# Opening a two-model kernel by single feature blocks: column sums on TensorE and in two accumulators

## The chip, the cores and the metric

The kernel runs on one core of one Trainium2 chip. The metric is the device time of one execution in microseconds; the median of three executions before the change is 1331.28 us (1328.23 to 1331.76).

## The reference

Two small models run one after the other on 512 tokens of 1024 features: each has two layers, and each layer begins with a modulation. What matters here is the first layer of the first model, up to its first products:

```python
cond = jax.nn.silu(c)                          # c: 1024 numbers
mod = cond @ ada_w[l] + ada_b[l]               # 1024 x 3072
shift, scale, gate = jnp.split(mod, 3, axis=-1)
h = x * (1.0 + scale[:, None, :]) + shift[:, None, :]
proj = h @ w_in                                # split into u, v, z_a, x_b, z_b
```

All of it is float32. The kernel gets that accuracy from fp32r products: every operand is split into a high part (rounded to fp32r) and a low part (the rest), and each product is three products, high by low, low by high, high by high.

## The kernel before

The features stand on the partitions, in 8 blocks k of 128 (`x[:, k, :]` is 128 x 512). The "opening" is the part that computes shift, scale and h of layer 0, and at the same time the first products that use h: the values of two heads (`open_values(k)`, L1084: 4 token blocks, 3 products each, banks 0 to 3) and the first 256 columns of u (`open_u(k)`, L1098: 6 products, banks 4 and 5). So a feature block is worth 18 products of 128x512. After the opening TensorE goes on with `values` on the next weight tile without a pause.

The blocks come in five chunks, `OPEN = ((0, 1), (1, 2), (2, 4), (4, 6), (6, 8))` (L76). For a chunk c:

- SP (`open_chunk`, L950) loads the shift and scale columns of `ada_w` in two transfers (`ada_first`, rows of 512 B for a single block, of 1 KB for a pair), then x, two pieces of the values' weights and one of u's weights. All go through SP's one queue in the order of the program; the loads of the next tiles follow (`load_values`, L974, which waits for the low parts of four and of eight blocks).
- Chunk 0's shift and scale are made by TensorE (L1117): 16 one-column products with `ada_first` as the weights and a column of cond as the moving operand, each two instructions. Wide products on constants (`keep_busy`, L1056) stand before and behind them.
- For chunks 1 to 4 VectorE sums over the 8 input blocks (`open_piece`, L2299): one multiply (L2304) and seven multiply-adds (L2306) into one accumulator, shift and scale apart. Each instruction waits for the one before it (`link`, L753). TensorE then sums over the partitions with a column of ones (`open_sums`, L1071; L1080), between `open_values` and `open_u` of the last block of the chunk before.
- VectorE adds the biases (`open_columns`, L2290; L2295, L2296) for the chunk.
- ScalarE makes the high parts of the weights (L1798, L1800) and of h (L1804); GpSimd makes h unrounded (`tmp`, L2716) and the low parts of the weights (L2720, L2724); VectorE makes the low part of h (`h_low`, L2270; L2274).
- `open_values(k)` waits for h's low part of block k, `open_u(k)` for the low part of u's weights. Ahead of block 7 stands one product on `ws` (L1129), which waits for a memset that VectorE does behind its last `h_low` (L2331 to L2332).

In each engine's stream the order is the order of the text; there is no planner in the opening.

Of the kernel before, what the change touches and what calls it, by code (L numbers as in the profile page):

```python
# [18 lines left out]
F32 = mybir.dt.float32  # L19
F32R = mybir.dt.float32r  # L20
I32 = mybir.dt.int32
ALU = mybir.AluOpType
# [53 lines left out]
OPEN = ((0, 1), (1, 2), (2, 4), (4, 6), (6, 8))  # L76
# [333 lines left out]
def build(nc, wt, adat, colst, matst, rmatst, xt, pos, wst, bst, poolt, decayt, rot, out):  # L410
# [17 lines left out]
    with ExitStack() as ctx:  # L428
# [6 lines left out]
        def place(name, shape, dt, offset=None):  # L435
# [3 lines left out]
            if offset is None:  # L439
# [64 lines left out]
        ada_first = [[place(f"ada_first{c}{e}", [P, SEC, P * (k1 - k0)], F32, o) for e, o in enumerate(at2)]  # L504
                     for c, ((k0, k1), at2) in enumerate(zip(OPEN, (
                         (area, area + 4 * KB), (area + 8 * KB, area + 12 * KB), (area + 16 * KB, area + 24 * KB),
                         (area + 32 * KB, ada_at), (area, area + 8 * KB))))]
# [107 lines left out]
        x_landed = [sem(f"x_landed{i}") for i in range(len(OPEN))]  # L615
# [10 lines left out]
        ada_first_landed = [sem(f"ada_first_landed{i}") for i in range(2 * len(OPEN))]  # L626
        open_landed = [sem(f"open_landed{i}") for i in range(len(OPEN))]
# [19 lines left out]
        first_cols = sem("first_cols")  # L647
# [300 lines left out]
        def _(sp):  # L948
            sp.dma_start(cols[:], colst).then_inc(cols_in, 16)
            def open_chunk(c):  # L950

                k0, k1 = OPEN[c]
                n = k1 - k0
                for e in range(2):
                    if c == 4 and e == 0:
                        sp.wait_ge(first_full, 1)
                    elif c == 4:
                        sp.wait_ge(open_acc, 2)
                    src = adat[SEC * e:SEC * e + SEC, :, P * k0:P * k1].rearrange("i p d -> p i d")
                    sp.dma_start(ada_first[c][e][:], src).then_inc(ada_first_landed[2 * c + e], 16)  # L960
                sp.dma_start(x[:, k0:k1, :], xt[:, k0:k1, :]).then_inc(x_landed[c], 16)
                bf, at0 = k_slot(k0)
                both = w_raw[bf][:, at0.start:at0.start + 512 * n].rearrange("p (k d) -> p k d", k=n)
                for h in range(2):
                    src = wt[h, :, HD * k0:HD * k1].rearrange("p (k d) -> p k d", k=n)
                    sp.dma_start(both[:, :, HD * h:HD * h + HD], src).then_inc(open_landed[c], 16)
                sp.dma_start(w_raw[wb[FIRST - 1]][:, HD * k0:HD * k1], wt[GH, :, HD * k0:HD * k1]).then_inc(open_landed[c], 16)

            for c in range(len(OPEN)):
                open_chunk(c)  # L970
                if c == 0:
                    sp.dma_start(mats[:], matst).then_inc(const_in, 16)
# [32 lines left out]
            def pieces(T):  # L1005

                for q in PIECES_WITH.get(T, ()):
                    if q >= 2 * SEC + 2:
                        sp.wait_ge(ada_done, pieces_summed(q - 1))
                    elif q == 2 * SEC:  # L1010
                        sp.wait_ge(open_acc, 2 * (len(OPEN) - 1))
# [37 lines left out]
        def _(pe):  # L1049
# [21 lines left out]
            def open_sums(c):  # L1071

                k0, k1 = OPEN[c]
                n = k1 - k0
                pe.wait_ge(const_in, 16)
                for e in range(2):
                    pe.wait_ge(open_acc, 2 * (c - 1) + e + 1)
                    for j in range(n):
                        at0 = 2 * P * e + P * j
                        ins = pe.matmul(bank[:, 6 + c % 2, n * e + j:n * e + j + 1], acc[:, c % 2, at0:at0 + P],  # L1080
                                        ones[:, 0:1], start=True, stop=True)
                ins.then_inc(first_full, 1)

            def open_values(k):  # L1084
# [24 lines left out]
            def opening():  # L1109
# [4 lines left out]
                for e in range(2):  # L1114
                    pe.wait_ge(ada_first_landed[e], 16)
                    for i in range(SEC):
                        ins = pe.matmul(bank[:, 6, e:e + 1], ada_first[0][e][:, i, :], cond[:, i:i + 1],  # L1117
                                        start=i == 0, stop=i == SEC - 1, skip_group_check=True)
                ins.then_inc(first_full, 1)
                keep_busy(4)  # L1120
                for c, (k0, k1) in enumerate(OPEN):
                    for k in range(k0, k1):
                        open_values(k)
                        if k == k1 - 1 and c + 1 < len(OPEN):
                            open_sums(c + 1)
                        open_u(k)
                        if k == DC - 2:
                            pe.wait_ge(ws_done, 1)
                            pe.matmul(bank[:, 7, :], ones, ws[:].rearrange("p h t -> p (h t)"), start=True,  # L1129
                                      stop=True).then_inc(rows_full, 1)  # L1130
# [514 lines left out]
        def _(act):  # L1645
# [143 lines left out]
            def opening():  # L1789
# [3 lines left out]
                for c, (k0, k1) in enumerate(OPEN):  # L1793
                    n = k1 - k0
                    act.wait_ge(open_landed[c], 48)
                    bf, w = k_slot(k0)
                    w = slice(w.start, w.start + 512 * n)
                    act.activation(w_hi[bf][:, w], w_raw[bf][:, w], ACT.Copy).then_inc(open_hi, 1)  # L1798
                    bf, w = wb[FIRST - 1], slice(HD * k0, HD * k1)
                    act.activation(w_hi[bf][:, w], w_raw[bf][:, w], ACT.Copy).then_inc(open_hi, 1)  # L1800
                    act.wait_ge(first_cols, c + 1)
                    act.wait_ge(x_landed[c], 16)
                    for k in range(k0, k1):
                        act.activation(h_hi[:, k, :], x[:, k, :], ACT.Identity, scale=h_scale[:, 0, k:k + 1],  # L1804
                                       bias=h_shift[:, 0, k:k + 1]).then_inc(h_hi_done, 1)
# [186 lines left out]
        def _(dve):  # L1992
# [15 lines left out]
            def ada_piece(q):  # L2008
# [9 lines left out]
                if k == 0:  # L2018
# [3 lines left out]
                    else:  # L2022
                        dve.wait_ge(first_full, len(OPEN))
# [266 lines left out]
            def open_columns(c):  # L2290

                k0, k1 = OPEN[c]
                n, bk = k1 - k0, 6 + c % 2
                dve.wait_ge(first_full, c + 1)
                dve.tensor_tensor(h_shift[:, 0, k0:k1], bank[:, bk, 0:n], col("ada_b", k0, n), ALU.add)  # L2295
                dve.scalar_tensor_tensor(h_scale[:, 0, k0:k1], bank[:, bk, n:2 * n], 1.0, col("ada_b", DC + k0, n),  # L2296
                                         ALU.add, ALU.add).then_inc(first_cols, 1)

            def open_piece(c, e):  # L2299

                k0, k1 = OPEN[c]
                to = acc[:, c % 2, 2 * P * e:2 * P * e + P * (k1 - k0)]
                dve.wait_ge(ada_first_landed[2 * c + e], 16)
                link(dve.tensor_scalar(to, ada_first[c][e][:, 0, :], cond[:, 0:1], None, ALU.mult))  # L2304
                for i in range(1, SEC):
                    ins = dve.scalar_tensor_tensor(to, ada_first[c][e][:, i, :], cond[:, i:i + 1], to, ALU.mult,  # L2306
                                                   ALU.add)
                    if i < SEC - 1:
                        link(ins)
                ins.then_inc(open_acc, 1)  # L2310

            def opening():

                dve.wait_ge(cond_done, 1)
                dve.tensor_scalar(eps_ln[:], col("eps", 0), 1.0 / ALPHA ** 2, None, ALU.mult)
# [5 lines left out]
                for c, (k0, k1) in enumerate(OPEN):  # L2321
                    if c > 0:
                        open_piece(c, 0)
                        if k0 - OPEN[c - 1][0] == 2:
                            h_low(k0 - 1)
                        open_piece(c, 1)
                    open_columns(c)
                    h_low(k0)
                h_low(DC - 1)
# [354 lines left out]
        def _(pool):  # L2684
# [23 lines left out]
            def opening():  # L2708

                for c, (k0, k1) in enumerate(OPEN):  # L2710
                    for k in range(k0, k1):
                        pool.wait_ge(first_cols, c + 1)
                        pool.wait_ge(x_landed[c], 16)
                        if k >= 2:
                            pool.wait_ge(h_lo_done, k - 1)
# [219 lines left out]
```

## Time and profile before

| | |
|---|---|
| median of three executions | 1331.28 us |
| profiled execution | 1326.56 us |
| its span, first to last instruction | 1324.7 us |
| mean granted TensorE clock | 0.993 |
| busy: TensorE, VectorE, ScalarE, GpSimd | 97%, 72%, 44%, 28% |
| moved by DMA | 155.16 MB, 117 GB/s over the span |

Times in the profile are counted from the span's start. A row of a timeline gives the start, the length, the engine, the line and operation with its operands, how many instructions are merged, and in brackets how long the engine stood idle ahead of it and who released it. The opening takes the first 75 us; it is where most of TensorE's idle 3% lies.

### The profile page before, as it was taken

To read this page: it belongs to the slowest core of one execution; us is meant where nothing else is said; L and a number is where in the kernel's file an instruction comes from. 1 tells how busy PE (TensorE), PEld (TensorE's weight loads), DVE (VectorE), ACT (ScalarE), POOL (GpSimd) and SP (SyncE) were. 2 spreads that over 40 slices of the span, in tenths; PEclk is the share of its full clock that TensorE was granted. 3 is DMA by queue.
4 is the path that set the end of the run, shared out by engine and by line. 5 is a ranking of instruction groups with operands and counts; after the bars stand their busy time and mean duration, and the time that the engine had idled before them with its cause. 6 is when DMAs were issued, how large, how long until landed. Compare 5 with 4: busy or idle time off the path is not lost.

```text
span 1324.7 us, 17699 instructions
## 1 busy us (share of the span) xinstructions
PE 1290.8 (97%) x6666; PEld 1095.2 (83%) x6666; DVE 957.2 (72%) x1468; ACT 581.6 (44%) x896; POOL 374.2 (28%) x278
## 2 busy tenths in 40 slices
PE   7799999999999999999999999999999999999997
PEld 5588888778897888888888978888888988888887
DVE  6777664786777668888768888777685577786664
ACT  1233322331254336666522486753452477734441
POOL 1410110045630004556434221122114312221122
PEclk8899999999999999999999999999999999999999
DMA  9446666636626731102144211223523111212111
GB/s 319 161 159 191 191 193 193 185 100 212 211 64 187 221 93 41 41 21 81 51 141 159 112 64 64 68 76 98 163 90 127 65 65 64 84 59 81 64 64 64
DMA packets 47652, 155.16 MB, mean 117 GB/s; under 512 B 6992, under 2 KB 23760, under 8 KB 36944
## 3 DMA queue, kind: packets, MB, share of 16 engines
q1 hardware_dynamic: 47568, 154.04, 37.0%
q8 instruction: 53, 0.87, 0.3%
q14 instruction: 31, 0.25, 0.1%
HBM read 151.92 MB, written 2.10 MB: 116 GB/s over the span
## 4 chain that ended last, share of the span: by engine, by line
PE 80%; DVE 7%; issue 6%; ACT 2%; POOL 2%; DMA 1%; SPq 1%; DVEq 0%; POOLq 0%; ACTq 0%
PE bank L1052 23%; PE bank L1054 22%; PE bank L1053 22%; PE bank L1436 2%; PE bank L1421 1%; PE bank L1440 1%; PE bank L1309 1%; DVE keep L2601 1%; PE bank L1612 1%; ACT w_hi L1659 1%; PE bank L1639 1%; PE bank L1637 1%; DMA x<-xt 1%; PE bank L1409 1%; PE bank L1408 1%
## 5 line engine op out<-in xcount | busy, mean ns | idle before, releaser
L1052 PE MATMUL bank<-h_lo,w_hi 128*128 128x512 f32 (+1 forms) x1048 | 401.2, 383 | 3.0 <-DVE w_lo L1999 2.2
L1054 PE MATMUL bank<-h_hi,w_hi 128*128 128x512 f32 (+1 forms) x1048 | 396.2, 378 | 0.0
L1053 PE MATMUL bank<-h_hi,w_lo 128*128 128x512 f32 (+1 forms) x1048 | 396.0, 378 | 0.0
L1999 DVE TENSOR_TENSOR w_lo<-w_raw,w_hi 128x2048 fp32r<-128x2048 f32 (+2 forms) x88 | 199.9, 2271 | 74.5 <-ACT w_hi L1659 74.4
L1052 PEld LDWEIGHTS bank<-h_lo,w_hi 128*128 128x128 f32 x1048 | 197.2, 188 | 40.1 <-issue 2.5
L1054 PEld LDWEIGHTS bank<-h_hi,w_hi 128*128 128x128 f32 x1048 | 197.1, 188 | 37.2
L1053 PEld LDWEIGHTS bank<-h_hi,w_lo 128*128 128x128 f32 x1048 | 197.3, 188 | 35.7 <-issue 0.5
L1659 ACT ACTIVATE w_hi<-w_raw 128x2048 fp32r<-128x2048 f32 (+2 forms) x87 | 159.3, 1831 | 91.6 <-PE bank L1054 86.2
L2027 DVE SCALAR_TENSOR_TENSOR acc<-ada_raw,cond_four,acc 128x1024 f32<-128x1024 f32 x62 | 88.6, 1428 | 3.3
L1787 ACT ACTIVATE tmp<-bank 128x512 f32<-128x512 f32 x48 | 28.6, 597 | 83.5 <-PE bank L1054 82.3
L2601 DVE TENSOR_TENSOR_SCAN keep<-keep,rmats 128x127 f32<-128x127 f32 (+2 forms) x64 | 57.9, 944 | 1.0
L2744 POOL TENSOR_TENSOR beta<-beta,mats 128x256 f32<-128x256 f32 (+1 forms) x40 | 41.4, 1060 | 58.7 <-ACT beta L1958 58.7
L1052 PE MATMUL bank<-mixc_lo,w_hi 128*128 128x512 f32 (+1 forms) x144 | 53.7, 373 | 0.0
L1054 PE MATMUL bank<-mixc_hi,w_hi 128*128 128x512 f32 (+1 forms) x144 | 52.6, 365 | 0.0
L1053 PE MATMUL bank<-mixc_hi,w_lo 128*128 128x512 f32 (+1 forms) x144 | 52.6, 365 | 0.0
L2702 POOL TENSOR_TENSOR sum<-sum,sqr 128x512 f32<-128x512 f32 x22 | 46.8, 2129 | 1.7
L2815 POOL TENSOR_TENSOR rope_t<-qr_f,sin 32x512 f32<-32x512 f32 x28 | 38.0, 1357 | 31.2 <-ACT qr_f L1930 28.8
L2689 POOL TENSOR_SCALAR mixc_hi<-sz 128x512 fp32r<-128x512 f32 x16 | 23.8, 1490 | 68.7 <-DVE sz L2435 68.7
L2769 POOL TENSOR_TENSOR mixf<-o_sum,ag 128x512 f32<-128x512 f32 x8 | 10.4, 1296 | 114.6 <-DVE o_sum L2656 114.6
L2701 POOL TENSOR_TENSOR sqr<-x 128x512 f32<-128x512 f32 x22 | 36.4, 1657 | 14.3 <-DVE x L2137 13.1
L2689 POOL TENSOR_SCALAR mixa_hi<-park 128x512 fp32r<-128x512 f32 x8 | 11.9, 1491 | 99.2 <-DVE park L2100 99.2
L2689 POOL TENSOR_SCALAR mixb_hi<-park 128x512 fp32r<-128x512 f32 x6 | 12.4, 2089 | 91.1 <-PE bank L1054 91.1
(367 smaller groups left out, 2697.7 us busy)
## 6 DMA issues: line engine op xcount, KB each, us to landing
w_raw<-wt SPq DMA_DIRECT2D x78, 1024.0 KB, 5.3
ada_raw<-adat SPq DMA_DIRECT2D x256, 128.0 KB, 3.0
ada_raw<-adat SPq DMA_DIRECT2D x32, 256.0 KB, 5.7
ada_first<-adat SPq DMA_DIRECT2D x6, 1024.0 KB, 10.3
w_raw<-wt SPq DMA_DIRECT2D x8, 640.0 KB, 3.9
spare_raw<-wt SPq DMA_DIRECT2D x3, 1024.0 KB, 5.1
ada_first<-adat SPq DMA_DIRECT2D x4, 512.0 KB, 6.0
w_raw<-wt SPq DMA_DIRECT2D x4, 512.0 KB, 5.3
```

Source lines behind the costliest of these rows:

```text
L1052: pe.matmul(dst, ah, bl, start=start, stop=False, skip_group_check=True)
L1053: pe.matmul(dst, al, bh, start=False, stop=False, skip_group_check=True)
L1054: return pe.matmul(dst, ah, bh, start=False, stop=stop, skip_group_check=True)
L1659: act.activation(w_hi[wb[T]][:, 0:n], w_raw[wb[T]][:, 0:n], ACT.Copy).then_inc(w_hi_done, 1)
L1999: dve.tensor_tensor(w_lo[wb[T]][:, 0:n], w_raw[wb[T]][:, 0:n], f(w_hi[wb[T]][:, 0:n]), ALU.subtract).then_inc(w_lo_done, 1)
L2027: dve.scalar_tensor_tensor(acc[:, g % 2, :], src, c, acc[:, g % 2, :], ALU.mult, ALU.add).then_inc(ada_done, 1)
L2601: ins = dve.tensor_tensor_scan(k, k, floor, 1.0, ALU.mult, ALU.max)
L2689: return pool.tensor_scalar(dst, src, 1.0, None, ALU.mult)
L2701: link(pool.tensor_tensor(sqr[:], x[:, n, :], x[:, n, :], ALU.mult))
L2702: ins = pool.tensor_tensor(sum2[:], sum2[:], sqr[:], ALU.add)
L2744: pool.tensor_tensor(blocks, blocks, strict.unsqueeze(1).broadcast_to([P, len(at), P]), ALU.mult).then_inc(seen_done, 1)
L2815: pool.tensor_tensor(rope_t[to, :], qr_f[of, :], sin1[of, :], ALU.mult).then_inc(qr_turned, 1)
```

## The change

The opening goes by single blocks. One transfer brings shift and scale of a block (rows of 512 B), and SP asks for `ada_first` one block ahead of x and the weights. Shift and scale of blocks 0, 1 and 2 (`DIRECT`) are made on TensorE by 16 one-column products each; those of block 1 stand ahead of all other products, those of block 2 behind block 0's. For blocks 3 to 7 (`SUMMED`) VectorE sums shift and scale together (256 wide), even input blocks in one accumulator and odd ones in another, so that an instruction waits for the last but one (`behind=1`); TensorE's sums over partitions move into the middle of `open_values` of the block before. ScalarE adds the biases and also makes h unrounded; VectorE makes all low parts; GpSimd has nothing of this left.

```diff
-OPEN = ((0, 1), (1, 2), (2, 4), (4, 6), (6, 8))
+DIRECT = (0, 1, 2)
+SUMMED = tuple(k for k in range(8) if k not in DIRECT)
...
-            def link(ins):
+            def link(ins, behind=0):
                 count[0] += 1
                 ins.then_inc(in_order[name], 1)
-                eng.wait_ge(in_order[name], count[0])
+                if count[0] > behind:
+                    eng.wait_ge(in_order[name], count[0] - behind)
...
+            def open_ada(k):
+                if k >= DC - 2:
+                    sp.wait_ge(first_full, k - (DC - 2) + 1)
+                src = adat[0:2 * SEC, :, P * k:P * k + P].rearrange("i p d -> p i d")
+                sp.dma_start(ada_first[k][:].rearrange("p e i d -> p (e i) d"), src).then_inc(ada_first_landed[k], 16)
...
+            open_ada(0)
+            open_block(0)
+            sp.dma_start(mats[:], matst).then_inc(const_in, 16)
+            open_ada(1)
+            for k in range(1, DC):
+                if k + 1 < DC:
+                    open_ada(k + 1)
+                open_block(k)
...
-                    pe.matmul(bank[:, 7, 0:NCOL - 1], cols[:, 0:P], cols[:, 0:NCOL - 1], start=True, stop=True)
+                    pe.matmul(bank[:, 5, 0:NCOL - 1], cols[:, 0:P], cols[:, 0:NCOL - 1], start=True, stop=True)
...
+            def open_columns(k):
+                bk = 7 - k % 2
+                if k in DIRECT:
+                    pe.wait_ge(ada_first_landed[k], 16)
+                    for e in range(2):
+                        for i in range(SEC):
+                            ins = pe.matmul(bank[:, bk, e:e + 1], ada_first[k][:, e, i, :], cond[:, i:i + 1],
+                                            start=i == 0, stop=i == SEC - 1, skip_group_check=True)
+                else:
+                    pe.wait_ge(const_in, 16)
+                    pe.wait_ge(open_acc, SUMMED.index(k) + 1)
+                    for e in range(2):
+                        ins = pe.matmul(bank[:, bk, e:e + 1], acc[:, k % 2, P * e:P * e + P], ones[:, 0:1],
+                                        start=True, stop=True)
                 ins.then_inc(first_full, 1)
...
                 for b in range(NB):
+                    if b == 2 and k + 1 in SUMMED:
+                        open_columns(k + 1)
...
+                open_columns(0)
                 keep_busy(4)
+                open_columns(1)
+                for k in range(DC):
+                    open_values(k)
+                    open_u(k)
+                    if k + 2 in DIRECT:
+                        open_columns(k + 2)
+                    if k == DC - 2:
+                        pe.wait_ge(ws_done, 1)
...
+                    act.wait_ge(first_full, k + 1)
+                    act.activation(shift, bank[:, bk, 0:1], ACT.Identity, bias=col("ada_b", k))
+                    link(act.activation(scale, bank[:, bk, 1:2], ACT.Identity, bias=mod[:, SEC + k:SEC + k + 1]))
+                    act.wait_ge(x_landed[k], 16)
+                    act.activation(h_hi[:, k, :], x[:, k, :], ACT.Identity, scale=scale,
+                                   bias=shift).then_inc(h_hi_done, 1)
+                    if k >= 2:
+                        act.wait_ge(h_lo_done, k - 1)
+                    act.activation(tmp[:, 2 + k % 2, :], x[:, k, :], ACT.Identity, scale=scale,
+                                   bias=shift).then_inc(h_v_done, 1)
...
+            def open_piece(k):
+                even, odd = acc[:, k % 2, 0:2 * P], acc[:, k % 2, 2 * P:4 * P]
+                dve.wait_ge(ada_first_landed[k], 16)
+                if k - 2 in SUMMED:
+                    dve.wait_ge(first_full, k - 1)
+                for i in range(SEC):
+                    to = (odd if i % 2 else even).rearrange("p (e d) -> p e d", e=2)
+                    src, c = ada_first[k][:, :, i, :], cond[:, i:i + 1]
+                    if i < 2:
+                        ins = dve.tensor_scalar(to, src, c, None, ALU.mult)
+                    else:
+                        ins = dve.scalar_tensor_tensor(to, src, c, to, ALU.mult, ALU.add)
+                    link(ins, int(i < SEC - 1))
+                dve.tensor_tensor(even, even, odd, ALU.add).then_inc(open_acc, 1)
+
+            def open_low(k):
+                bf, w = k_slot(k)
+                dve.wait_ge(open_hi, 2 * k + 1)
+                dve.tensor_tensor(w_lo[bf][:, w], w_raw[bf][:, w], f(w_hi[bf][:, w]), ALU.subtract).then_inc(open_lo, 1)
+                bf, w = wb[FIRST - 1], slice(HD * k, HD * k + HD)
+                dve.wait_ge(open_hi, 2 * k + 2)
+                dve.tensor_tensor(w_lo[bf][:, w], w_raw[bf][:, w], f(w_hi[bf][:, w]), ALU.subtract).then_inc(open_lo, 1)
+                h_low(k)
...
+                for k in range(DC):
+                    if k + 1 in SUMMED:
+                        open_piece(k + 1)
+                    open_low(k)
```

The POOL opening (L2710 to L2725) is removed; ahead of the loop VectorE writes 1 + the bias of scale into `mod` for ScalarE.

## Rows read from the trace of the kernel before

**Rows 1.** The page: busy us, share of the span and instructions of each engine.
```profile
PE 1290.8 (97%) x6666; PEld 1095.2 (83%) x6666; DVE 957.2 (72%) x1468; ACT 581.6 (44%) x896; POOL 374.2 (28%) x278
```
**Rows 2.** Windows of five microseconds.
```profile
core 0: us, PE busy (x) PEld busy (x) DVE busy (x) ACT busy (x) POOL busy (x), PEclk, DMA share, GB/s
...
10.00:15.00 5.00, 5.00 (x21) 4.88 (x20) 1.39 (x3) 0.86 (x2) 2.04 (x3) 1.00 1.13 323
...
25.00:30.00 5.00, 4.80 (x12) 3.79 (x13) 4.71 (x11) 1.58 (x2) 0.73 (x1) 0.53 1.10 353
...
55.00:60.00 5.00, 2.76 (x13) 1.96 (x12) 4.75 (x10) 0.00 (x0) 0.24 (x1) 1.00 0.00 0
```
**Rows 3.** Waits of the first 80 us: total us, times, longest.
```profile
ACT h_hi L1804 <- DVE h_scale L2296: 39.3, 5, 11.2
...
PE bank L1080 <- DVE acc L2306: 6.6, 5, 2.8
```
**Rows 4.** Timeline of VectorE in the opening and just behind it.
```profile
25.92 3.61 DVE L2306 SCALAR_TENSOR_TENSOR acc<-ada_first,cond,acc 128x256 f32<-128x256 f32 x7
29.45 0.35 DVE L2304 TENSOR_SCALAR acc<-ada_first,cond 128x256 f32<-128x256 f32 x1
...
48.67 0.16 DVE L2295 TENSOR_TENSOR h_shift<-bank,cols 128x2 f32<-128x2 f32 x1 [0.70 <-PE bank L1080]
...
52.34 5.27 DVE L2306 SCALAR_TENSOR_TENSOR acc<-ada_first,cond,acc 128x256 f32<-128x256 f32 x7
57.53 0.68 DVE L2274 TENSOR_TENSOR h_lo<-tmp,h_hi 128x512 fp32r<-128x512 f32 x1
...
62.82 0.16 DVE L2295 TENSOR_TENSOR h_shift<-bank,cols 128x2 f32<-128x2 f32 x1 [0.70 <-PE bank L1080]
...
73.79 0.74 DVE L2083 BATCH_NORM_STATS2 v_stats<-tmp 128x6 f32<-128x256 f32 x2
```
**Rows 5.** Timeline of TensorE in the opening.
```profile
5.63 6.96 PE L1117 MATMUL bank<-cond,ada_first 128*128 128x1 f32 x32 [0.49 <-DMA ada_first<-adat]
12.45 2.96 PE L1059 MATMUL bank<-cols 128*128 128x196 f32 x8
...
25.20 0.80 PE L1052 MATMUL bank<-w_lo,h_hi 128*128 128x512 f32 x1 [0.90 <-DVE h_lo L2274]
...
29.64 0.44 PE L1053 MATMUL bank<-w_hi,h_lo 128*128 128x512 f32 x1
...
33.49 1.02 PE L1080 MATMUL bank<-mats,acc 128*128 128x1 f32 x4 [2.84 <-DVE acc L2306]
...
46.99 0.50 PE L1080 MATMUL bank<-mats,acc 128*128 128x1 f32 x4
...
69.98 1.02 PE L1129 MATMUL bank<-ws,mats 128*128 128x512 f32 x2
...
71.07 0.39 PE L1053 MATMUL bank<-w_hi,h_lo 128*128 128x512 f32 x1
...
74.97 0.39 PE L1052 MATMUL bank<-w_lo,h_hi 128*128 128x512 f32 x1
```
**Rows 6.** Weight loads of two lines: ns min/median/max, first and last start.
```profile
L1117 PEld LDWEIGHTS bank<-cond,ada_first x32: 287/333/333, 5.6 to 12.2; 128*128 128x128 f32 x32
...
L1080 PEld LDWEIGHTS bank<-mats,acc x28: 186/190/338, 19.0 to 62.5; 128*128 128x128 f32 x28
```
**Rows 7.** The chain in order of time: start us, us, what.
```profile
88.73 1.78 PE bank L1492 x16
...
277.92 1.68 PE bank L1301 x16
```
**Rows 8.** Timeline of ScalarE around the opening's end.
```profile
63.08 1.53 ACT L1804 ACTIVATE h_hi<-x,h_shift,h_scale 128x512 fp32r<-128x512 f32 x2 [11.16 <-DVE h_scale L2296]
...
74.84 0.30 ACT L1826 ACTIVATE v_sd<-v_mv,cols 128x2 f32<-128x2 f32 x1 [1.21 <-DVE v_mv L2086]
```
**Rows 9.** Timeline of VectorE: the last norm of the first values.
```profile
85.68 0.74 DVE L2093 TENSOR_SCALAR vn<-tmp,v_mv,v_rs 128x256 f32<-128x256 f32 x2
```

More of the change, by code:

```diff
@@ L501, in build @@
         KB = 1024
[L504 to L507, printed above, removed]
+        ada_first = [place(f"ada_first{k}", [P, 2, SEC, P], F32, o)
+                     for k, o in enumerate((*(area + 8 * KB * i for i in range(5)), ada_at, area, area + 8 * KB))]
         vn = place("vn", [P, 2, NB, HD], F32, area)
@@ L614, in build @@
         const_in = sem("const_in")
-        x_landed = [sem(f"x_landed{i}") for i in range(len(OPEN))]
+        x_landed = [sem(f"x_landed{i}") for i in range(DC)]
         rmats_in = sem("rmats_in")
@@ L625, in build @@
         ada_landed = [sem(f"ada_landed{i}") for i in range(2)]
-        ada_first_landed = [sem(f"ada_first_landed{i}") for i in range(2 * len(OPEN))]
-        open_landed = [sem(f"open_landed{i}") for i in range(len(OPEN))]
+        ada_first_landed = [sem(f"ada_first_landed{i}") for i in range(DC)]
+        open_landed = [sem(f"open_landed{i}") for i in range(DC)]
+        bias_done = sem("bias_done")
         open_hi = sem("open_hi")
@@ new lines, in open_block @@
+            def open_block(k):
+                sp.dma_start(x[:, k, :], xt[:, k, :]).then_inc(x_landed[k], 16)
+                bf, at0 = k_slot(k)
+                for h in range(2):
+                    sp.dma_start(w_raw[bf][:, at0.start + HD * h:at0.start + HD * h + HD],
+                                 wt[h, :, HD * k:HD * k + HD]).then_inc(open_landed[k], 16)
+                sp.dma_start(w_raw[wb[FIRST - 1]][:, HD * k:HD * k + HD],
+                             wt[GH, :, HD * k:HD * k + HD]).then_inc(open_landed[k], 16)
@@ L1069, in _ @@
             layer = [0]
[L1071 to L1081, printed above, removed]
+            def open_columns(k):
[12 more added lines that the diff above has]
+                                        start=True, stop=True)
                 ins.then_inc(first_full, 1)
@@ L1113, in opening @@
                 pe.wait_ge(cond_done, 1)
[L1114 to L1119, printed above, removed]
-                keep_busy(4)
[L1121 to L1130, printed above, removed]
+                open_columns(0)
+                keep_busy(4)
+                open_columns(1)
[6 more added lines that the diff above has]
+                        pe.wait_ge(ws_done, 1)
+                        pe.matmul(bank[:, 7, :], ones, ws[:].rearrange("p h t -> p (h t)"), start=True,
+                                  stop=True).then_inc(rows_full, 1)
                 h_seen[0] = DC
@@ L1792, in opening @@
                 act.activation(cond[:], col("c", 0, 16), ACT.Silu).then_inc(cond_done, 1)
[L1793 to L1797, printed above, removed]
+                act.wait_ge(bias_done, 1)
+                for k in range(DC):
+                    act.wait_ge(open_landed[k], 48)
+                    bf, w = k_slot(k)
                     act.activation(w_hi[bf][:, w], w_raw[bf][:, w], ACT.Copy).then_inc(open_hi, 1)
-                    bf, w = wb[FIRST - 1], slice(HD * k0, HD * k1)
+                    bf, w = wb[FIRST - 1], slice(HD * k, HD * k + HD)
                     act.activation(w_hi[bf][:, w], w_raw[bf][:, w], ACT.Copy).then_inc(open_hi, 1)
[L1801 to L1805, printed above, removed]
+                    bk, shift, scale = 7 - k % 2, h_shift[:, 0, k:k + 1], h_scale[:, 0, k:k + 1]
+                    act.wait_ge(first_full, k + 1)
[8 more added lines that the diff above has]
+                                   bias=shift).then_inc(h_v_done, 1)
                 act.wait_ge(early_used, 1)
@@ L2299, in open_piece @@
[L2299 to L2310, printed above, removed]
+            def open_piece(k):
[12 more added lines that the diff above has]
+                dve.tensor_tensor(even, even, odd, ALU.add).then_inc(open_acc, 1)
@@ L2320, in opening @@
                             dve.tensor_copy(dst[n * e:n * e + n, :, i], src[n * i:n * i + n, :]).then_inc(cond_spread, 1)
[L2321 to L2329, printed above, removed]
+                for k in range(DC):
+                    if k + 1 in SUMMED:
+                        open_piece(k + 1)
+                    open_low(k)
                 dve.wait_ge(layer0_in, 32)
```

51 lines of the change are left out of this document (5 added, 46 removed).

## The prediction

> **What bounds the kernel now.** I read the page first: TensorE is busy 97% of the span [rows 1], so a change pays only where it idles or runs slowly. The windows show that place: the opening. At 25 to 30 us TensorE counts 4.80 of 5 us as busy, but at a granted clock of 0.53; at 55 to 60 us it has the full clock and is busy 2.76 of 5 us, with VectorE at 4.75 and no DMA [rows 2]. The waits name what is late: ScalarE waits 39.3 us for the scale columns, TensorE 6.6 us for `acc` [rows 3]. The timeline of VectorE has the beat: the columns of two chunks come at 48.67 and 62.82, 14.15 us apart, 7.1 us for a feature block [rows 4]. TensorE needs 18 products for a block: 17 starts from 71.07 to 74.97 give 0.229 each [rows 5], 4.1 us. So VectorE sets the end, and the opening's last product starts just ahead of 74.97; from there TensorE runs on. I work out the new place of that point.
>
> **Stage 1, up to block 2: TensorE's own work.** Chunk 0's sums start at 5.63, when the first of two transfers is there. Now one transfer brings both halves; the second 0.52 MB at 0.32 MB/us (10 to 15 us in [rows 2]) is 1.6 us: 7.3. The 32 instructions then take 12.45 - 5.63 = 6.8 us [rows 5]: 14.1. Four wide products, 2.96 us [rows 5]: 17.1. Then comes what is new on the path: block 1's 32 instructions, ahead of all products. Which level of TensorE's clock they meet decides. The first 32 have weight loads of 333 ns where later one-column products have 190 [rows 6]: that is the lower level (1.2 GHz), though the column of the windows says 1.00 there. The engine was busy without a break from 5.63, and it stayed low. Now it stays in such one-column work but for the 2.96 us, so I take the low price again: 6.8, to 23.9. Bounds: 3.4 (16 narrow instructions at the higher level, 2.4 GHz, take 1.68 [rows 7]) and 6.8.
>
> The Trainium skill ("TensorE: Matmul & The Clock Gate", section "What's actually happening") says that the default state is throttled and that activity releases it. Taken so, the first 6.8 us would have released the clock and block 1's sums would cost 3.4; [rows 6] do not agree, since all 32 loads stay at 333 but the first. That reading is a rival below.
>
> Block 0's 18 products: at the low level they come every 0.43 us; after products had resumed at 25.20 the level rose by 29.64, the first short one [rows 5], 4.4 us later. I take 5.5, as one case is no rule: 13 products low, 5 at 0.229: 23.9 + 5.5 + 1.2 = 30.6. Block 2's 32 instructions follow, at the high level 3.4: 34.0. Here the clock may fall again. It was high at 29.64 and is low again at 33.49, behind 2.84 us of wait (the four one-column instructions there take 1.02, those at 46.99 0.50 [rows 5]), and it held at 55 to 60 us with 2.24 us idle among wide products [rows 2]. One-column work did not raise it, so I take it that it does not hold it either. If the fall comes at the end of block 2's sums, block 1's first 13 products cost 0.2 more each: 2.6. If it comes at their start: 3.4 for the sums and 2.6 for products, 6.0. Without a fall 0. I take 2.6. Block 1's products end at 34.0 + 4.1 + 2.6 = 40.7.
>
> h of block 2 is ready before: from the end of the sums ScalarE makes shift and scale (two of 128x1; nearest is 128x2 in 0.30 [rows 8], I take 0.25 each and 0.1 for the link; bounds 0.16, VectorE's [rows 4], and 0.6 for both), h_hi and h unrounded (two in 1.53 [rows 8]), then VectorE h_lo 0.68 [rows 4]; 2.9 with handovers. 36.9.
>
> **Stage 2, blocks 3 to 7: VectorE's beat.** A block costs VectorE one piece and three low parts. The multiply-adds of 128x256 came every 3.61/7 = 0.516 with each waiting for the last [rows 4]. With the wait on the last but one, I take 0.40: two independent 128x256 reads (the norm's) take 0.74 in all, 0.33 apart [rows 4], and I add 0.07 for the third operand. Piece: two multiplies at 0.30 (0.35 long [rows 4]), six at 0.40, the last link 0.1, the add of the halves 0.42: 3.5. Low parts: 128x512 0.68 twice and 128x256 0.40; back to back 1.7. Beat 5.2, against 7.1. Bounds for the multiply-add: 0.33 (beat 4.8) and 0.75, the 5.27/7 with GpSimd at work beside it [rows 4] (beat 7.7); the change takes GpSimd's work away, so I stay near the lower end. The second loop gives 4.9: h_lo(k), 6 products 1.4, sums 0.5 [rows 5], ScalarE 2.2, h_lo 0.7, handovers. It takes over if pieces are cheaper than I think. TensorE's 4.1 + 0.5 for a block hides in either.
>
> Block 3: sums at 40.7 + 1.4 + 0.5 = 42.6, h_lo at 45.4 (VectorE, free since 36.9, has piece 4 and the weights' low parts done by 41.4). Blocks 4, 5, 6: 3 x 5.2, 61.0. Block 7 has no piece behind it: 4.9, 65.9. The product on `ws` waits for the memset behind h_lo: +0.4; then 0.46 and 18 products (69.98 to 74.97 is 4.99 in all [rows 5]): 71.3. Before, 74.97: 3.7 earlier.
>
> **Costed at nothing.** Rows of 512 B load at 0.30 to 0.32 MB/us, wider ones at 0.35 [rows 2]: 8.4 MB of `ada_first` and 5.5 MB of the rest take 28 + 16 us, so block 7 lands at about 47, 12 us ahead of its use; `ws` stands behind block 7 and 1 MB of weights on SP's queue, 51, 15 ahead. The two waits in `open_ada` (first_full 1 and 2, at 14 and 24) hold nothing: SP comes to them later. ScalarE has 3.3 us of work in a beat of 5.2. Behind the opening VectorE starts the norms some 1.7 us later against TensorE, as ScalarE's split of the next tile begins only behind its last h: the norm's last write ended at 86.42, TensorE's use started at 88.73 [rows 7, 9], so the cover is 2.3; I charge 0.1. Without it up to 1.7 is lost.
>
> Sum: 3.7 - 0.1 = 3.6 us. The profiled execution took 1326.56 (span 1324.7, and 1.9 around it), 4.7 below the median of the runs; I take the gain off the median: 1331.3 - 3.6 = 1327.7.
>
> **Rivals.**
> 1. The clock holds through block 2's sums: for it, 55 to 60 us at full clock with half the time idle. 2.6 more: 1325.1.
> 2. The released clock: block 1's sums at 3.4, block 0's products at the high level (13 x 0.2): 3.4 + 2.6 + 3.6 = 9.6, 1321.7. Against it [rows 6].
> 3. The clock falls at the start of block 2's sums: 6.0 instead of 2.6, gain 0.2: 1331.1.
> 4. Slower: the multiply-adds do not gain from the second accumulator and pay for the split 2 x 128 operands. The beat eats the 3.6 us in three blocks from 6.4 on, which is 0.55 an instruction; at 0.65 (between 0.516 and the 0.75 bound) the beat is 7.2, 6.0 lost: 1333.7; at 0.75 1335.2. Against it: the row with 0.75 is that with GpSimd's splits beside it.
> 5. The gain is kept in the opening but given back behind it, where the norms come late: 1.7 lost, 1329.4; against it the 2.3 of cover.
>
> **Chances.** Forecast 0.36, rival 1 0.27, rival 2 0.09, rival 3 0.12, rival 4 0.11, rival 5 0.05. About 0.3%, 4 us, is what a measurement can tell here. Faster by more: nearly all of 1 and 2 and a third of the forecast, 0.46; slower by more: the upper part of 4 and some of what I did not see, 0.11; the rest, 0.43, within. The range reaches from rival 2 to rival 4, 1321.5 to 1333.5; the forecast's own is 1325.5 to 1330.
>
> **What would show it.** Right: weight loads of 333 ns in block 1's sums, first wide product at about 24, columns of blocks 4 to 6 every 5.2 us, last opening product at 70 to 72, VectorE (not DMA) ahead of TensorE's waits there. Wrong: loads of 190 ns before 24 us; multiply-adds over 0.5 apart; TensorE waiting for a landing; idle at the spatial products.

## The result, and the profile after

The changed kernel takes 1319.56 us (median of five runs, 1316.24 to 1322.98); five runs of the kernel before beside it have a median of 1328.23 (1327.32 to 1331.76). The ratio is 0.9927 [0.9909, 0.9945]: faster by 7 to 12 us, where the prediction had 3.6 off 1331.28, 1327.7, and a range that ended at 1321.5. The profiled execution after has a span of 1318.4 us and took 1320.33.

First the page's line of TensorE, VectorE, ScalarE and GpSimd, the answer to [rows 1]:

```profile
PE 1296.2 (98%) x6722; PEld 1103.1 (84%) x6722; DVE 942.1 (71%) x1456; ACT 590.4 (45%) x926; POOL 347.6 (26%) x254
```

The windows of five microseconds, as [rows 2]:

```profile
core 0: us, PE busy (x) PEld busy (x) DVE busy (x) ACT busy (x) POOL busy (x), PEclk, DMA share, GB/s
...
10.00:15.00 5.00, 5.00 (x23) 5.00 (x24) 1.08 (x2) 0.63 (x4) 1.15 (x2) 1.00 1.16 291
...
25.00:30.00 5.00, 5.00 (x22) 4.08 (x21) 4.06 (x11) 1.63 (x4) 0.00 (x0) 1.00 1.13 319
30.00:35.00 5.00, 5.00 (x35) 4.57 (x35) 0.90 (x2) 1.88 (x5) 0.00 (x0) 0.89 1.13 316
35.00:40.00 5.00, 5.00 (x19) 4.04 (x18) 4.81 (x12) 0.89 (x3) 0.00 (x0) 0.77 1.13 315
...
45.00:50.00 5.00, 4.98 (x26) 3.85 (x24) 4.97 (x14) 2.77 (x6) 0.00 (x0) 1.00 1.03 332
```

From 10 us on TensorE's one wait in the opening is 0.40 us, ahead of the product on `ws` at 63.38; at 55 to 60 us it was busy for 2.76 of 5 before. At 45 to 50 us VectorE is full too (4.97): the two run almost level. The timeline of TensorE, as [rows 5]:

```profile
7.41 6.96 PE L1080 MATMUL bank<-cond,ada_first 128*128 128x1 f32 x32 [2.28 <-DMA ada_first<-adat]
14.22 2.96 PE L1061 MATMUL bank<-cols 128*128 128x196 f32 x8
16.98 6.83 PE L1080 MATMUL bank<-cond,ada_first 128*128 128x1 f32 x32
23.66 0.77 PE L1054 MATMUL bank<-w_lo,h_hi 128*128 128x512 f32 x1
...
27.15 0.40 PE L1056 MATMUL bank<-w_hi,h_hi 128*128 128x512 f32 x1
...
29.43 3.63 PE L1080 MATMUL bank<-cond,ada_first 128*128 128x1 f32 x32
...
33.71 0.49 PE L1054 MATMUL bank<-w_lo,h_hi 128*128 128x512 f32 x1
33.99 0.63 PE L1055 MATMUL bank<-w_hi,h_lo 128*128 128x512 f32 x1
...
37.36 0.39 PE L1054 MATMUL bank<-h_lo,first_hi 128*128 128x512 f32 x1
...
38.74 0.39 PE L1054 MATMUL bank<-w_lo,h_hi 128*128 128x512 f32 x1
...
43.45 0.50 PE L1054 MATMUL bank<-w_lo,h_hi 128*128 128x512 f32 x1
...
48.35 0.50 PE L1054 MATMUL bank<-w_lo,h_hi 128*128 128x512 f32 x1
...
63.38 1.13 PE L1132 MATMUL bank<-ws,mats 128*128 128x512 f32 x2 [0.40 <-DVE ws L2340]
...
68.44 0.39 PE L1054 MATMUL bank<-w_lo,h_hi 128*128 128x512 f32 x1
```

Of the 128x512 products, the wide ones, one of 0.63 is at the lower level of the clock, one of 0.39 at the higher. Block 0's products begin at 23.66, short ones at 27.15, 3.5 us later; block 2's sums take 29.43 to 32.91; the level falls at about 33.9 and is back at 37.36; block 2's products begin at 38.74, block 3's at 43.45, block 4's at 48.35, 4.90 apart. 68.44 is the first product behind the opening (74.97 before): 6.53 earlier. From there to the span's end it is 1318.4 - 68.44 = 1250.0 us; before, 1324.7 - 74.97 = 1249.7. So in these two profiles the whole gain lies in the opening.

In the kernel before the level had come up sooner. Two more rows of its TensorE timeline, the first products of block 0:

```profile
15.55 0.73 PE L1052 MATMUL bank<-w_lo,h_hi 128*128 128x512 f32 x1
16.12 0.40 PE L1053 MATMUL bank<-w_hi,h_lo 128*128 128x512 f32 x1
```

There the second product was short already, 0.6 us behind the first.

The beat, in VectorE's timeline, one block of it (compare [rows 4]):

```profile
43.32 0.61 DVE L2308 TENSOR_SCALAR acc<-ada_first,cond 128x256 f32<-128x256 f32 x2
43.84 2.46 DVE L2310 SCALAR_TENSOR_TENSOR acc<-ada_first,cond,acc 128x256 f32<-128x256 f32 x6
46.33 0.42 DVE L2312 TENSOR_TENSOR acc<-acc 128x256 f32<-128x256 f32 x1
46.68 0.68 DVE L2318 TENSOR_TENSOR w_lo<-w_raw,w_hi 128x512 fp32r<-128x512 f32 x1
47.28 0.41 DVE L2321 TENSOR_TENSOR first_lo<-first_raw,first_hi 128x256 fp32r<-128x256 f32 x1
47.62 0.68 DVE L2282 TENSOR_TENSOR h_lo<-tmp,h_hi 128x512 fp32r<-128x512 f32 x1
48.22 0.61 DVE L2308 TENSOR_SCALAR acc<-ada_first,cond 128x256 f32<-128x256 f32 x2
```

Six multiply-adds take 2.46, 0.41 each, and no row has an idle time in brackets: the beat is VectorE's own work. The weight loads of the one-column products, as [rows 6]:

```profile
L1080 PEld LDWEIGHTS bank<-cond,ada_first x96: 188/333/337, 7.4 to 32.8; 128*128 128x128 f32 x96
```

The median of 96 is 333 ns. Block 0's and block 1's sums take 6.96 and 6.83 us, the lower level, while the granted column reads 1.00 up to 30 us. The waits of the first 75 us (total us, times, longest), as [rows 3]:

```profile
DVE h_lo L2282 <- ACT tmp L1812: 20.8, 5, 5.4
ACT h_shift L1805 <- PE bank L1080: 14.8, 3, 6.5
ACT h_shift L1805 <- PE bank L1086: 13.1, 5, 4.8
...
PEld bank L1054 <- DVE h_lo L2282: 1.8, 4, 0.5
```

TensorE's wait for `acc` is gone; its weight loads now wait up to 0.5 us a block for VectorE's `h_lo`, so VectorE is just ahead of TensorE as the pace. ScalarE's 39.3 us for the columns has become 14.8 + 13.1 = 27.9, all for TensorE's sums, and VectorE's largest wait is for ScalarE's `tmp`, in the blocks ahead of its beat and in block 7.

### The profile page after: what moved, and what is told of

Its sections match the earlier page's. It is cut to its first block, busy times and chain, and to the rows that moved or that the text cites. A ratio compares the mean times of both kernels' runs of the same rounds, so it can differ in the third digit from the quotient of the medians.

```text
span 1318.4 us, 17815 instructions
## 1 busy us (share of the span) xinstructions
PE 1296.2 (98%) x6722; PEld 1103.1 (84%) x6722; DVE 942.1 (71%) x1456; ACT 590.4 (45%) x926; POOL 347.6 (26%) x254
## 4 chain that ended last, share of the span: by engine, by line
PE 84%; DVE 8%; issue 4%; ACT 2%; POOL 1%; DMA 1%; SPq 0%; DVEq 0%; POOLq 0%; ACTq 0%
PE bank L1054 23%; PE bank L1056 23%; PE bank L1055 23%; PE bank L1439 2%; PE bank L1424 1%; PE bank L1080 1%; PE bank L1443 1%; PE bank L1312 1%; DVE keep L2609 1%; PE bank L1615 1%; ACT w_hi L1662 1%; PE bank L1640 1%; PE bank L1642 1%; PE bank L1412 1%; PE bank L1411 1%
## 5 line engine op out<-in xcount | busy, mean ns | idle before, releaser
L2710 POOL TENSOR_TENSOR sum<-sum,sqr 128x512 f32<-128x512 f32 x22 | 46.9, 2130 | 1.7
L2697 POOL TENSOR_SCALAR mixc_hi<-sz 128x512 fp32r<-128x512 f32 x16 | 23.9, 1493 | 68.7 <-DVE sz L2443 68.7
```

Source lines behind the costliest of these rows:

```text
L2697: return pool.tensor_scalar(dst, src, 1.0, None, ALU.mult)
L2710: ins = pool.tensor_tensor(sum2[:], sum2[:], sqr[:], ALU.add)
```

## The experiments

"Opening's end" below is the start of the first product behind the opening, read in each profile as above; "the rest" is the span less that.

**e1_copy.** The changed kernel unaltered, run again.

> The changed kernel once more, unaltered. In the first profiles the part behind the opening is as long as before (1318.4 - 68.4 = 1250.0 us against 1324.7 - 75.0 = 1249.7), so theory A: all the gain lies in the opening, and the 2.4 us between the gain of the two profiled executions (6.3 us) and that of the medians (8.7) is where the lower clock level falls in an opening, which differs from one execution to the next. Then this profile has another end of the opening (64 to 71 us) and the same 1249.5 to 1250.5 us behind it, and about 9 us less than before in the runs. Theory B, a gain behind the opening that one profile missed: the part behind is shorter than 1249 us.

Measured: 1320.79 (six runs), ratio 0.9932 [0.9915, 0.9949]; opening's end 70.86, the rest 1249.5. TensorE's timeline:

```profile
30.24 4.79 PE L1080 MATMUL bank<-cond,ada_first 128*128 128x1 f32 x32
34.89 0.77 PE L1054 MATMUL bank<-w_lo,h_hi 128*128 128x512 f32 x1
...
38.88 0.59 PE L1054 MATMUL bank<-w_lo,h_hi 128*128 128x512 f32 x1
...
41.16 0.39 PE L1054 MATMUL bank<-w_lo,h_hi 128*128 128x512 f32 x1
```

Here block 2's sums take 4.79 instead of 3.63: the level falls inside them, with TensorE busy all the time, and block 1's products are slow up to 38.88. Block 2 starts 2.4 us later than in the first profile, and so does the opening's end. The beat is again 4.90. One and the same kernel has openings 2.4 us apart by where the level stands.

**e2_one_wait.** Two accumulators, but each multiply-add waits for the one before it:

```diff
-                    link(ins, int(i < SEC - 1))
+                    link(ins)
```

> Each multiply-add waits for the one before it again (two accumulators stay). Theory A, VectorE's beat sets blocks 4 to 6: seven waits at about 0.1 us more make a piece 0.7 us longer and the beat 5.6 instead of 4.9 us; 2 to 2.5 us slower than the changed kernel, 1321.8. Rival, the loop through TensorE, ScalarE and VectorE sets the 4.9 and VectorE has room: beat 4.9 to 5.1, under 0.6 us slower.

Measured: 1322.78, ratio 0.9947 [0.9926, 0.9967]; opening's end 73.84, the rest 1250.0. VectorE's row and, below it, the waits in TensorE's timeline:

```profile
46.84 3.09 DVE L2310 SCALAR_TENSOR_TENSOR acc<-ada_first,cond,acc 128x256 f32<-128x256 f32 x6
...
51.98 0.50 PE L1054 MATMUL bank<-w_lo,h_hi 128*128 128x512 f32 x1 [0.90 <-DVE h_lo L2282]
57.76 0.50 PE L1054 MATMUL bank<-w_lo,h_hi 128*128 128x512 f32 x1 [0.95 <-DVE h_lo L2282]
```

0.515 an instruction, as before the change, for 0.41; the beat is 5.78 and TensorE waits 0.9 us a block for h's low part. The clock goes as in e1_copy (low again from 35.1 to 39.6), whose opening ends 3.0 us earlier, at 70.86. Of the 3.0, 0.3 is there when block 2's products begin (41.49 for 41.16); the other 2.6 is three blocks at 5.78 for 4.90, which is what the shorter waits are worth. The medians, 2.0 apart with overlapping intervals, don't settle it; the rows do. That refutes rival 4: the multiply-adds do gain from waiting on the last but one, which the second accumulator allows.

**e3_low_on_pool.** The weights' low parts go back from VectorE to GpSimd (one of the two shown):

```diff
             def open_low(k):
...
-                dve.wait_ge(open_hi, 2 * k + 1)
-                dve.tensor_tensor(w_lo[bf][:, w], w_raw[bf][:, w], f(w_hi[bf][:, w]), ALU.subtract).then_inc(open_lo, 1)
...
                 h_low(k)
...
+                    pool.wait_ge(open_hi, 2 * k + 1)
+                    pool.tensor_tensor(w_lo[bf][:, w], w_raw[bf][:, w], f(w_hi[bf][:, w]), ALU.subtract).then_inc(open_lo, 1)
...
```

> The low parts of the weights go back to GpSimd, which is free of everything else in the opening; VectorE keeps the pieces and the low part of h. Theory A, GpSimd's work beside VectorE's lengthens VectorE's instructions (7 of them took 5.27 instead of 3.61 us before): VectorE saves 0.94 us for a block and loses 1.0 to 1.7, beat 5.0 to 5.7, 0 to 2.4 us slower than the changed kernel. Rival, the lengthening does not matter since GpSimd works early, in the gap before the beat: beat 4.0 to 4.7 and 1 to 2.5 us faster.

Measured: 1323.22 (twelve runs), ratio 0.9963 [0.9943, 0.9983]; opening's end 74.66, the rest 1249.7. VectorE, and then GpSimd, in the same microseconds:

```profile
46.28 2.12 DVE L2308 TENSOR_SCALAR acc<-ada_first,cond 128x256 f32<-128x256 f32 x2
48.33 2.46 DVE L2310 SCALAR_TENSOR_TENSOR acc<-ada_first,cond,acc 128x256 f32<-128x256 f32 x6
...
51.16 1.75 DVE L2282 TENSOR_TENSOR h_lo<-tmp,h_hi 128x512 fp32r<-128x512 f32 x1
```

```profile
46.17 1.34 POOL L2715 TENSOR_TENSOR w_lo<-w_raw,w_hi 128x512 fp32r<-128x512 f32 x1 [6.05 <-ACT w_hi L1800]
47.48 0.78 POOL L2718 TENSOR_TENSOR first_lo<-first_raw,first_hi 128x256 fp32r<-128x256 f32 x1
```

VectorE gives 1.0 us of work away and loses more: beside GpSimd's two subtractions its two multiplies take 2.12 for 0.61, and an h_lo that meets them 1.75 for 0.68. The six multiply-adds start when GpSimd is through and keep 2.46. The beat is 5.98 on the mean of three blocks and the opening ends 3.8 us later than in e1_copy. By the runs the gain of the change shrinks to about half (0.37% for e1_copy's 0.68%, with intervals that just overlap). So in the profile moving the low parts to VectorE pays although it adds work to the engine that paces.

**e4_direct_one.** TensorE makes block 0's columns alone; VectorE takes blocks 1 and 2 as well:

```diff
-DIRECT = (0, 1, 2)
+DIRECT = (0,)
...
-                open_columns(1)
```

> Only block 0's columns by one-column products on TensorE; blocks 1 to 7 by pieces on VectorE. Theory A, the direct sums of blocks 1 and 2 (6.7 us at the lower level, 3.6 at the higher) are what the opening waits for, as VectorE stands idle 15 us in its first 36: block 3 begins 7 to 8 us earlier, then the 4.9 us beat; end of the opening 60 to 62, 6 to 8 us faster than the changed kernel, 1312 to 1314. Rival, they earn their place: two more pieces at 4.9 us stand on VectorE's path and the transfers hold the last blocks (the last lands at about 47): no gain, or 2 to 5 us slower, 1320 to 1325.

Measured: 1314.0 (1312.28 to 1314.4), ratio 0.9875 [0.9855, 0.9896]; opening's end 60.75, the rest 1251.85. The 64 one-column instructions of 10.5 us are off TensorE, whose first wide product starts at 18.40 instead of 23.66, and the level, once up at 21.7, does not fall again in the opening. ScalarE's timeline has the next limit, the landings of the weights:

```profile
41.49 0.63 ACT L1799 ACTIVATE w_hi<-w_raw 128x512 fp32r<-128x512 f32 x1 [2.62 <-DMA first_raw<-wt]
...
46.78 0.63 ACT L1799 ACTIVATE w_hi<-w_raw 128x512 fp32r<-128x512 f32 x1 [2.49 <-DMA first_raw<-wt]
```

For blocks 5 and 6 these landings come last, behind the sums of their columns, and TensorE's blocks stand 5.39 and 5.29 apart instead of 4.90. The changed kernel's own bound up to block 2 was TensorE's one-column work. Without that of blocks 1 and 2 the opening ends 7.7 us earlier than in the first profile of the changed kernel and 10.1 earlier than in e1_copy; the medians differ by 5.6 and 6.8. Part of what the medians lack is in the rest, 1251.85, where the granted clock is 0.66 at 355 to 360 us; the profiles of the kernel before and the two of the changed kernel have no such stretch there.

**e6_direct_two.** TensorE makes the columns of blocks 0 and 1:

```diff
-DIRECT = (0, 1, 2)
+DIRECT = (0, 1)
```

> Block 2's columns by a piece on VectorE; blocks 0 and 1 stay on TensorE. Theory A, block 2's direct sums cost TensorE 3.5 to 4.8 us and a fall of the clock, and VectorE has room for its piece before 26 us: block 2 starts at about 34 instead of 39 to 41, the 4.9 us beat follows, the opening ends at 64, 4 to 5 us faster than the changed kernel, about 1315.5, and less spread since the level does not fall. Rival, the piece costs a beat of VectorE: same as the changed kernel within 1 us.

Measured: 1317.15 (1312.31 to 1322.17), ratio 0.9908 [0.9882, 0.9934]; opening's end 61.4 in the profile, the rest 1252.1. TensorE:

```profile
17.30 3.81 PE L1080 MATMUL bank<-cond,ada_first 128*128 128x1 f32 x32
20.97 0.68 PE L1054 MATMUL bank<-w_lo,h_hi 128*128 128x512 f32 x1
...
24.44 0.43 PE L1056 MATMUL bank<-w_hi,h_hi 128*128 128x512 f32 x1
```

In this one profile block 1's sums ran at the higher level, 3.81 us for 6.83, and the level fell behind them until 24.4. The work ahead of 17.3 is that of the other profiles. So the second sums can go either way, and the runs of this kernel lie 10 us apart; its median can't be told from the changed kernel's. The longer rest has a stretch at the lower level at 355 to 365 us, as in e4_direct_one. The one profile does not tell what block 2's piece on VectorE is worth, since its gain comes together with that of the level.

**e7_warm_start.** More than twice the products on constants (196 columns) ahead of block 0's sums:

```diff
-                keep_busy(3)
+                keep_busy(7)
```

> Three becomes seven of the wide products on constants ahead of block 0's sums, so TensorE is at wide work from 2.9 to about 8.0 us, 0.6 us into the time when the columns could start. Theory A, wide products raise the level and one-column sums do not: block 0's sums run at least in part with weight loads of 190 ns, the sums of blocks 0 and 1 take 7 to 10.5 instead of 13.6 us, the first product of block 0 comes at 17 to 20.5 instead of 23.5; 3 to 6 us faster than the changed kernel. Rival, the level is low for the first 20 us whatever runs: loads of 333 ns in all the sums and 0.6 to 1 us slower.

Measured: 1319.82, ratio 0.9921 [0.9899, 0.9943]; no gain over the changed kernel. TensorE is busy from 2.85 us on, and still the one-column products of both blocks take 6.83 each and the first short wide product comes at about 29.4; opening's end 71.27, near e1_copy's. Theory A's gain of 3 to 6 us did not come: the loads are those of the rival.

**e9_no_keep.** The products on constants between the sums of blocks 0 and 1 are left out:

```diff
-                keep_busy(4)
```

> The changed kernel without the wide products on constants between block 0's and block 1's one-column sums (keep_busy(4) left out; keep_busy(3) ahead of block 0 stays). Theory A (TensorE's own work sets the time up to block 2, and these products do not raise its clock): block 1's sums start about 2.8 us earlier, the first wide product at about 20.9 instead of 23.7, and the opening ends 2.5 to 3 us earlier unless the level falls longer in block 2's sums: median 1315.5 to 1319. Theory B (the products help the clock up): the level rises 2 us or more later, counted from the first wide product on, and the time stays at 1319 to 1322.

Measured: 1318.87 (four runs), ratio 0.9916 [0.9889, 0.9943]; opening's end 64.45, the rest 1255.0.

```profile
20.71 0.77 PE L1054 MATMUL bank<-w_lo,h_hi 128*128 128x512 f32 x1
...
25.12 0.42 PE L1055 MATMUL bank<-w_hi,h_lo 128*128 128x512 f32 x1
...
26.98 3.63 PE L1080 MATMUL bank<-cond,ada_first 128*128 128x1 f32 x32
30.47 0.49 PE L1054 MATMUL bank<-w_lo,h_hi 128*128 128x512 f32 x1
```

The products were 2.96 us of TensorE's path, and the level rises no later without them: 4.4 us behind the first wide product, where the changed kernel and its other variants have 3.0 to 5.7. Theory A holds for the start. Here the level did not fall behind block 2's sums, so the fall is not certain either. Two slow stretches behind the opening, at 355 to 365 and 415 to 425 us, go with a rest that is 5 us longer than the changed kernel's and took the profiled run's gain back; by the medians a gain of the edit is not shown.

**e5_before_again, e10_before_third, e11_before_fourth.** The kernel before, unaltered, run three more times.

> The kernel before, unaltered, for a second profile. The runs of before lie in two groups, spans of 1324 to 1326 and of 1328 to 1331 us, with granted clocks of 0.993 and 0.990 to 0.992. Theory A: the whole spread is made in the opening, where the clock falls in the waits of VectorE's chain; the part behind it is 1249.5 to 1250.5 us again and the opening's end lies between 74 and 81. Theory B: something behind the opening differs, the opening ends at 75 and the rest is longer.

> The kernel before, unaltered, a third look. Theory A (its runs differ by how often TensorE's clock falls behind the waits of 2.2 to 2.6 us in the opening): the part behind the opening is again 1249.7 to 1250.0 us, and a longer span comes with one more slow stretch ahead of the opening's end. Theory B (the runs differ behind the opening): the part behind it is longer by what the span is over 1324.7.

> The kernel before, unaltered, a fourth look, for a run of its longer group (spans 1328 to 1331). Theory A: opening's end at 78 to 81 with more slow stretches, the part behind it 1249.7 to 1250.0 us. Theory B: opening's end near 75, the part behind it longer.

Measured spans 1326.0, 1329.1, 1329.5; opening's end 76.1, 75.8, 76.6; the rest 1249.9, 1253.3, 1252.9. e5_before_again fits its theory A: of its 1.3 us, 1.1 lie in the opening. Theory A of the other two fell: these longer runs are longer behind the opening, by 3.2 and 3.6 us. The place is one wait, at 424 us; first the profile shown ahead of the prediction, then e10_before_third:

```profile
424.07 0.50 PE L1052 MATMUL bank<-h_lo,w_hi 128*128 128x512 f32 x1 [2.20 <-DVE w_lo L1999]
```

```profile
427.12 0.80 PE L1052 MATMUL bank<-h_lo,w_hi 128*128 128x512 f32 x1 [3.27 <-DVE w_lo L1999]
...
430.28 0.43 PE L1053 MATMUL bank<-h_hi,w_lo 128*128 128x512 f32 x1
```

The wait is 3.27 for 2.20, there is one of 0.97 just ahead of it, and the level is low until 430.3, seven products at some 0.2 us more each. Together this is about the 3.6 us; e11_before_fourth has the wait with 3.26 and the low level behind it too. The changed kernel has the wait at 417.55 with 2.31, and e7_warm_start and e9_no_keep have the long form of it (3.26 in both). So variants of the changed kernel can draw it; its own two profiles did not.

**e8_one_direct_early.** e4_direct_one, with the sums' reduction ahead of the waits of `open_values`, the first multiply-adds ahead of block 0's h_lo, block 7's h ahead of its weights, and `ws` loaded earlier. The core of the edit, indentation shortened:

```diff
-DIRECT = (0, 1, 2)
+DIRECT = (0,)
...
 def open_values(k):                           # TensorE
+    if k + 1 in SUMMED:
+        open_columns(k + 1)
...
     pe.wait_ge(h_lo_done, k + 1)
...
-        if b == 2 and k + 1 in SUMMED:
-            open_columns(k + 1)
...
+    open_low(0)                               # VectorE; h_low now apart
+    open_piece(1)
+    h_low(0)
+    for k in range(1, DC - 1):
+        open_piece(k + 1)
         open_low(k)
+        h_low(k)
+    h_low(DC - 1)
+    open_low(DC - 1)
```

> On top of one direct block (14 us faster than before): a block's sums over partitions go ahead of the waits of the block before instead of into its middle; VectorE makes block 0's low parts of the weights before piece 1; for block 7 ScalarE and VectorE make h first and the weights' parts when they land; the loads of ws and bs stand ahead of the next tile's. Theory A, with one direct block the tail is held by the landing of block 7 at about 50 us and 4 us of serial work behind it: TensorE starts block 7 at 52 to 53, the opening ends at 57 to 58, 2.5 to 3.5 us faster than with one direct block, 1310.5 to 1311.5. Rival, VectorE's 4.9 us beat from block 1 on holds the end: within 1 us of 1314.

Measured: 1313.19 (1311.58 to 1316.73), ratio 0.9879 [0.9859, 0.9898]; opening's end 59.63, the rest 1250.2. The opening is 1.1 us shorter than in e4_direct_one; the times can't be told apart, so the 2.5 to 3.5 us of theory A did not come. Both beat the changed kernel by about 6 us. The time is the rival's, its cause is not: the landings hold both kernels in blocks 5 and 6 (here ScalarE waits 2.62 and 2.36 us for them, up to 41.62 and 46.77), and ahead of that TensorE's sums stand 4.59 apart, not 4.9.

## Why the prediction was wrong

Direction and mechanism were right: the gain lies in the opening, TensorE's own work sets the time up to block 2 and VectorE's beat behind it. The size was too small. The distance is 8.1 us: 4.7 of it is the base, 2.0 stage 1, 0.9 the beat; of the other 0.5, 0.8 is that the profile after took longer than its median, less 0.3 that the rest did not give.

**The base, 4.7 us.** The step that failed most is "I take the gain off the median": 1331.3 - 3.6. The working was made in a profiled execution of 1326.56; taken off that, it gives 1323.0, against 1320.33 for the profiled execution after. The median shown was one of three runs, two of them above 1331. The five runs beside the result have 1328.23, the seventeen beside e1_copy 1327.96. The profiles of the kernel before show what the long runs hold: 3.2 to 3.6 us more behind the opening, at the wait at 424 us, far from the change. A sum against one profile has to be compared with that profile's like, or with a median of many runs. But the base is not all: of the 4.7, 3.1 is the median of three against that of five. Taken off 1328.23 the forecast would have been 1324.6, still 5.1 too high, for the medians gain 8.7 where 3.6 was forecast. 2.6 of that is in the two profiles, in the terms that follow; 2.5 is not, and its cause stays open.

**Stage 1, 2.0 us.** The landing (7.3; measured 7.41), block 0's sums (14.1; 14.22) and block 1's sums at the low price (23.9; 23.66) held, as [rows 5, 6] had it. The rise of the level was taken 5.5 us behind the first wide product; it came after 3.5, and block 0's products ended 1.2 us earlier than forecast (29.43 for 30.6). The 5.5 was worked out from the row at 25.20, and "it stayed low" held only up to the end of the products on constants: the rows at 15.55 and 16.12, shown above, have a rise after 0.6 in the same profile, and the prediction did not use them. Block 2's sums took 3.5 for 3.4. The fall was taken at 13 slow products, 2.6 us; it came inside block 1's products and covered eight, 1.6 us. So block 2's products began at 38.74 instead of 40.7. This term is a draw: in e1_copy the same kernel starts block 2 at 41.16, a little worse than forecast. There the fall came inside block 2's sums, between the forecast and rival 3.

**The beat, 0.9 us.** The piece was to be 3.5 and the low parts 1.7, beat 5.2; it is 4.90. The multiply-add was right (0.40; measured 0.41, e2_one_wait 0.515 with a wait on the one before). Wrong was the summing: I added durations of rows, but neighbours overlap. The three low parts last 0.68, 0.41 and 0.68, yet from the first one's start to the next piece it is 48.22 - 46.68 = 1.54; the piece is 3.36 from start to start. Over blocks 4 to 6 that is 3 x 0.3. The second loop, 4.9, was never the later one in sight: VectorE has no idle time in the beat. Block 7 cost 4.85 for 4.9.

Costed at nothing, and rightly: the loads (TensorE waits for no landing behind 7.41), and the norms behind the opening (the rest is 1250.0 for 1249.7, so rival 5 did not come).

**Rivals.** 2, the released clock, did not come in either profile of the changed kernel: 333 ns is the median of the loads. e6_direct_two shows that it can, once in seven profiles in which block 1's sums stand there. Rival 1, no fall, is in e9_no_keep. Rival 4 is refuted by e2_one_wait, rival 5 by the rest. Rival 4's prices were also uneven: the beat of 4.8 counts six instructions at the new cost, that of 7.7 seven, that of 6.4 eight; with the piece's six multiply-adds alone 0.65 makes a beat of 6.7 and 0.75 one of 7.3. At 0.41 it did not matter. No rival had the number, 1319.56, since all were counted from 1331.28.

What stays open: the medians gain 8.7 [7.3, 12.1] us where the two first profiles differ by 6.2. The opening's end of the kernel before is 75.0 to 76.6 in four profiles, that of the changed kernel 68.4 and 70.9, so the opening is worth 4 to 8 us. Two of the four profiles of the kernel before have the long wait at 424 us and neither of the changed kernel's two, but two of its seven variants do; whether the changed kernel draws it less often was not settled. Not measured apart are the single blocks instead of pairs, the place of the sums in the middle of `open_values`, and ScalarE in GpSimd's place for h unrounded.

## What to carry to other kernels

Count an engine's beat from start to start of its rows, not by the sum of their durations, and compare it with the next engine's. Before taking a sum off a median, see how far the profiled execution stands from that median and where in the program runs of the same kernel differ. When the pacing engine idles early and another is full, as VectorE and TensorE here up to 25 us, look first at which one does the work there: DIRECT = (0,) alone took another 5.6 to 6.8 us off the changed kernel's median.

## What was not expected of the hardware

- TensorE busy from 7.4 to 23.7 us without a break stayed at the lower level in six of the seven profiles of kernels with both sums there, and more than twice the products on constants ahead (e7_warm_start) changed nothing; the level came up 3.0 to 5.7 us after 128x512 products had begun. In the four profiles of the kernel before, where those products follow the products on constants almost at once, it came up 0.6, 1.0, 1.9 and 2.3 us after. So the first wide product alone does not set the point, and what does is open. In the six profiles that have block 2's sums the level fell inside them four times (they then take 4.65 to 4.79 us), a microsecond behind them once, and once not at all.
- In the profile after, the granted column reads 1.00 up to 30 us, though products are long and loads take 333 ns up to 26.7. Ahead of the column's first fall only the lengths of the instructions told the level.
- GpSimd's subtractions of 128x512 and 128x256 slowed VectorE's multiplies from 0.61 to 2.12 for the pair and h_lo from 0.68 to 1.75 (e3_low_on_pool). The six multiply-adds started behind them there and kept 0.41 each, but they are not exempt: in the kernel before seven took 5.27 at 52.34, with GpSimd at work from 52.13 to 55.24, and 3.61 at 25.92 [rows 4].
